# First v chunks in two column halves, earlier weight requests, sample chunks behind the zb chunks

### Which function is being tuned?

```python
h = rmsnorm(x) * norm_g
b, c, u, za, v, zb = split(h @ w_in)           # 1024 -> 6 * 512
cu = c * u
y_a = b * conv3([state_conv, cu]) * silu(za)   # 3 taps over time, by channel
mean = trailing means of [state_pool, v], windows 2/4/8/16, one for each 128 channels
y_b = ((mean - v) @ pool_w[group]) * pool_scale * silu(zb)
x = x + concat(y_a, y_b) @ w_out
y = rmsnorm(x) * final_g                       # and the new states of conv and pool
```

### What does the change do?

The v chunks 3 and 2 of block 0 are made in two halves of 256 tokens: the first half after the transposes of groups 0 and 1, the second after those of groups 2 and 3. The filling matmuls between the later transposes go. The gain is copied from PSUM by ScalarE and not by VectorE, and VectorE's order over groups 0 to 3 is another. Weight piece 0 is asked for ahead of the first root, and the others earlier too; x of the samples, the constants and the pool state wait for pieces 0 and 3. The chunks of the samples come behind all zb chunks of block 0. The pool weights lie in memory with the partition outermost, so that a partition is 2 KB in one piece.

```diff
...
     fg_d = din("fg", [128, D]).ap()
     win_d = din("w_in", [128, W_TOT]).ap()
     const_d = din("consts", [128, 16 + 8 * NS]).ap()
-    pw_d = din("pw", [4, 128, 128]).ap().rearrange("g c d -> c g d")
+    pw_d = din("pw", [128, 4 * 128]).ap()
     wout_d = din("w_out", [128, NKC * D]).ap()
     yp = dout("yp", [SEQ, D]).ap()
     ys_d = dout("ys", [NS * TPOS, D]).ap()
...
         GROUP = {0: (0, S), 1: (1,), 2: (2,), 3: (3,)}
         CHUNKS = []
         for b in range(4):
-            CHUNKS += [(x, "v", g) for x in GROUP[b] for g in GS_DOWN]
-            CHUNKS += [(x, "zb", g) for g in GS_DOWN for x in GROUP[b]]
+            CHUNKS += [(x, kind, g) for x in GROUP[b] for kind in ("v", "zb") for g in GS_DOWN]
             for j in range(4):
                 CHUNKS += [(x, kind, j) for kind in ("u", "c", "za", "b") for x in GROUP[b]]
         PLACE = {c: i for i, c in enumerate(CHUNKS)}
...
         pe_out = Count(sem("pe_out"), ALL_UNITS)
 
         a_sq = Count(sem("a_sq"), SQ)
+        a_g = Count(sem("a_g"), [0, 1])
         a_ev = Count(sem("a_ev"), SUBS[:9])
         a_ch = Count(sem("a_ch"), [c for c in CHUNKS if c[1] in ("v", "zb", "u", "za")])
         a_t1 = Count(sem("a_t1"), BJ)
 
         d_init = Count(sem("d_init"), ["zeros", "halo"])
         d_sc = Count(sem("d_sc"), ["in"])
-        d_g = Count(sem("d_g"), [0, 1])
         d_xs = Count(sem("d_xs"), HALVES + list(range(8, 16)))
         d_ev = Count(sem("d_ev"), range(4))
         d_ch = Count(sem("d_ch"), [c for c in CHUNKS if c[1] in ("c", "b")])
...
                 if place >= 4:
                     was = CHUNKS[place - 4]
                     pe.wait_ge(evac(was).sem, evac(was).n(was))
-                elif place < 2:
-                    pe.wait_ge(d_g.sem, d_g.n(place))
                 if kind == "v" and i < 2 and b in (1, 2, 3):
                     pe.wait_ge(d_th.sem, d_th.n(last_in_bank(b - 1, 1 - i)))
                 piece, off, width = W_TABLE[COLS[kind] + 128 * i]
...
                     ins = t.matmul(bank[:, 0:n], lhsT=w_in[:, off + kc * width:off + kc * width + 128],
                                    rhs=hT_of(b)[:, kc, 0:n], start=(kc == 0), stop=(kc == NKC - 1))
                 ins.then_inc(pe_ch.up(c), 1)
+
+            def first_columns(g, h):
+
+                c = (0, "v", g)
+                piece, off, width = W_TABLE[COL_V + 128 * g]
+                pe.wait_ge(m_w[piece], 16)
+                pe.wait_ge(a_g.sem, a_g.n(PLACE[c]))
+                pe.wait_ge(d_xs.sem, d_xs.n((0, 1)))
+                pe.wait_ge(a_ev.sem, a_ev.n(2 * h + 1))
+                pe.wait_ge(d_ev.sem, d_ev.n(2 * h + 1))
+                cs = slice(256 * h, 256 * h + 256)
+                for kc in range(NKC):
+                    ins = t.matmul(pP[PLACE[c]][:, cs], lhsT=w_in[:, off + kc * width:off + kc * width + 128],
+                                   rhs=hT[0][:, kc, cs], start=(kc == 0), stop=(kc == NKC - 1))
+                if h == 1:
+                    ins.then_inc(pe_ch.up(c), 1)
 
             def pool_map(b, g):
                 pe.wait_ge(d_pl.sem, d_pl.n((b, g)))
...
             keep_busy(3)
             first_transposes(1)
             keep_busy(4)
+            first_columns(3, 0)
+            first_columns(2, 0)
             first_transposes(2)
-            keep_busy(4)
             first_transposes(3)
+            first_columns(3, 1)
+            first_columns(2, 1)
+            for g in (1, 0):
+                project(0, "v", g)
             for g in GS_DOWN:
-                project(0, "v", g)
-                if g == 1:
+                if g == 0:
                     transposes(16, 0)
+                project(0, "zb", g)
             for g in GS_DOWN:
                 project(S, "v", g)
             for g in GS_DOWN:
-                project(0, "zb", g)
                 project(S, "zb", g)
             for j in range(4):
                 project(0, "u", j)
...
                 t.activation(out=junk[0:m, :], in_=src[0:m, :], func=AF.Square,
                              accum_out=dst[0:m, gs:gs + 1]).then_inc(a_sq.up((kind, gs)), 1)
 
+            def take_gain(i):
+                act.wait_ge(pe_g.sem, pe_g.n(i))
+                if i == 1:
+                    act.wait_ge(d_xs.sem, d_xs.n((0, 1)))
+                t.activation(out=gb[:, i * 512:(i + 1) * 512], in_=pP[i][:, :], func=AF.Copy).then_inc(a_g.up(i), 1)
+
             def first_evacuate(gs):
                 act.wait_ge(pe_tr.sem, pe_tr.n((gs, 0)))
                 t.activation(out=hT[0][:, 0:4, gs * 128:(gs + 1) * 128], in_=first_bank(gs, 0),
...
             act.wait_ge(p_id.sem, p_id.n("neghalf"))
             t.activation(out=junk[:, 0:1], in_=neghalf[:, 0:1], func=AF.Silu).then_inc(a_sq.up("warm"), 1)
             square("x", 0)
+            take_gain(0)
             square("x", 1)
+            take_gain(1)
             square("x", 2)
             first_evacuate(0)
             square("x", 3)
             first_evacuate(1)
             first_evacuate(2)
             first_evacuate(3)
+            for g in GS_DOWN:
+                take_v(0, g)
             square("x", 16)
             for g in GS_DOWN:
-                take_v(0, g)
-                if g == 1:
+                if g == 0:
                     evacuate(16)
+                take_zb(0, g)
             for g in GS_DOWN:
                 take_v(S, g)
             for g in GS_DOWN:
-                take_zb(0, g)
                 take_zb(S, g)
             for j in range(4):
                 take_u(0, j)
...
 
             def first_normalise(gs):
                 dve.wait_ge(p_rx.sem, p_rx.n(gs))
-                dve.wait_ge(d_g.sem, d_g.n(1))
                 if gs >= 2:
                     dve.wait_ge(pe_tr.sem, pe_tr.n((gs - 2, 1)))
                 for h in range(2):
                     cs = slice(h * 512, (h + 1) * 512)
+                    if (gs, h) == (0, 1):
+                        dve.wait_ge(pe_g.sem, pe_g.n(h))
+                    else:
+                        dve.wait_ge(a_g.sem, a_g.n(h))
                     t.scalar_tensor_tensor(out=xsb[gs % 2][:, cs], in0=xt[gs][:, cs], scalar=rx[:, gs:gs + 1],
-                                           in1=gb[:, cs], op0=ALU.mult,
+                                           in1=pP[1][:, :] if (gs, h) == (0, 1) else gb[:, cs], op0=ALU.mult,
                                            op1=ALU.mult).then_inc(d_xs.up((gs, h)), 1)
 
             def first_evacuate(gs):
...
             for i in range(16):
                 ins = t.memset(invcnt[:, i:i + 1], 1.0 / (i + 1))
             ins.then_inc(d_init.up("halo"), 1)
-            for i in range(2):
-                dve.wait_ge(pe_g.sem, pe_g.n(i))
-                t.tensor_copy(out=gb[:, i * 512:(i + 1) * 512], in_=pP[i][:, :]).then_inc(d_g.up(i), 1)
             first_normalise(0)
-            for gs in range(3):
-                first_normalise(gs + 1)
-                first_evacuate(gs)
+            first_normalise(1)
+            first_evacuate(0)
+            first_evacuate(1)
+            first_normalise(2)
+            first_normalise(3)
+            first_evacuate(2)
             first_evacuate(3)
             normalise(16, 0)
             dve.wait_ge(m_const, 16)
...
             t.affine_select(out=ident_bf[:], in_=ident_bf[:], compare_op=ALU.not_equal, fill=1.0, base=0,
                             pattern=[[-1, 128]], channel_multiplier=1).then_inc(p_id.up("bf"), 1)
             pool.wait_ge(p_id.sem, p_id.n("neghalf"))
+            w_piece(0)
             rstd("x", 0)
-            w_piece(0)
+            w_piece(1)
+            w_piece(2)
             rstd("x", 1)
-            w_piece(1)
+            w_piece(3)
             rstd("x", 2)
-            w_piece(2)
-            w_piece(3)
+            w_piece(4)
             rstd("x", 3)
-            w_piece(4)
             w_piece(5)
             w_piece(6)
-            t.dma_start(out=pw[:], in_=pw_d).then_inc(m_pw, 16)
-            rstd("x", 16)
+            t.dma_start(out=pw[:].rearrange("p g d -> p (g d)"), in_=pw_d).then_inc(m_pw, 16)
             w_piece(7)
             w_piece(8)
             w_piece(9)
+            rstd("x", 16)
             for g in GS_DOWN:
                 window_sums(0, g)
             w_out_half(0)
...
                 t.dma_start(out=dst, in_=xtile(gs)[0:m, :]).then_inc(m_ys if gs == 16 else m_y[gs % NXS], 16)
 
             t.dma_start(out=gain_row, in_=ng_d).then_inc(m_g, 16)
-            for gs in (0, 1, 2, 3, 16):
+            for gs in range(4):
                 load_x(gs)
+            sp.wait_ge(m_w[0], 16)
+            load_x(16)
             t.dma_start(out=consts[:], in_=const_d).then_inc(m_const, 16)
+            sp.wait_ge(m_w[3], 16)
             t.dma_start(out=v_ext_s[:, :, 0:240], in_=sp_d).then_inc(m_sp, 16)
             sp.wait_ge(m_w[6], 16)
             load_x(4)
...
     fg = np.ascontiguousarray(np.broadcast_to(np.asarray(final_g, f), (128, D)))
```

(2 more changed lines are left out.)

### What does the profiler show before the change?

The page is one execution under the profiler, slowest core; times in us unless marked ns, Lnnn a source line. Parts: engine busy times, 40 slices in busy tenths (PEclk is TensorE's granted clock), DMA queues, the critical chain, the costliest instruction groups (busy, mean ns, idle before and its releaser), DMA issues.

```text
span 266.4 us, 4385 instructions; the slowest of 8 cores (264.9 to 266.4 us)
## 1 busy us (share of the span) xinstructions
PE 251.3 (94%) x1348; PEld 116.2 (44%) x1348; DVE 164.2 (62%) x271; ACT 96.7 (36%) x179; POOL 93.9 (35%) x139
## 2 busy tenths in 40 slices
PE   6869998999998999999999999999999999999980
PEld 2234554555444444444444444444444444444430
DVE  1662576566895734788867527888766327656473
ACT  2553332344244736143213452442134332222231
POOL 1579875002113398611012588110023980000121
PEclk9999999999999999999999999999999999999996
DMA  5999999999900886122202870222213200000033
GB/s 125 251 201 163 170 166 202 205 204 209 204 26 0 316 265 176 35 46 41 39 0 118 271 241 6 39 42 43 39 76 142 104 0 0 0 0 3 1 157 157
DMA packets 18424, 29.88 MB, mean 112 GB/s; under 512 B 11361, under 2 KB 12513, under 8 KB 17634
## 3 DMA queue, kind: packets, MB, share of 16 engines
q1 hardware_dynamic: 16146, 21.09, 26.4%
q0 software_dynamic: 2256, 8.52, 19.2%
HBM read 26.78 MB, written 9.24 MB: 135 GB/s over the span
## 4 chain that ended last, share of the span: by engine, by line
PE 78%; DMA 13%; DVE 2%; issue 2%; ACT 1%; POOL 1%; SPq 1%; POOLq 0%; ACTq 0%; DVEq 0%
PE pP L400 56%; PE pO L441 11%; PE pP L441 10%; DMA w_in_bf<-w_in 9%; DMA xt<-xp 4%; PE pW L410 1%; ACT junk L527 1%; PE pT L373 1%; DVE xt L752 1%; DVE xsb L666 0%; DVE xt L759 0%; SPq L936 0%; POOL rx L850 0%; ACT hT L540 0%; DVE xsb L676 0%
## 5 line engine op out<-in xcount | busy, mean ns | idle before, releaser
L400 PE MATMUL pP<-hT,w_in_bf 128*128 128x512 bf16 x768 | 171.8, 379 | 1.7 <-DMA w_in_bf<-w_in 1.0
L400 PEld LDWEIGHTS pP<-hT,w_in_bf 128*128 128x128 bf16 x768 | 73.8, 98 | 88.0 <-issue 2.3
L527 ACT ACTIVATE junk<-xt 128x1024 bf16<-128x1024 f32 x32 | 33.8, 1056 | 49.6 <-DVE xt L752 42.0
L847 POOL TENSOR_SCALAR rh<-ssh 128x1 f32<-128x1 f32 (+1 forms) x17 | 4.2, 245 | 98.4 <-ACT junk L527 98.4
L593 ACT ACTIVATE A<-cu_ext,consts_sb 128x512 f32<-128x512 f32 x16 | 11.6, 724 | 52.2 <-DVE cu_ext L721 49.8
L441 PE MATMUL pP<-w_out_bf,mix 128*128 128x512 bf16 x128 | 29.3, 379 | 0.0
L441 PE MATMUL pO<-w_out_bf,mix 128*128 128x512 bf16 x128 | 29.2, 379 | 0.0
L759 DVE SCALAR_TENSOR_TENSOR xt<-xt,rh,fgb 128x1024 f32<-128x1024 f32 x16 | 21.8, 1360 | 5.9 <-POOL rh L850 5.9
L880 POOL TENSOR_TENSOR s2buf<-v_ext 128x526 f32<-128x526 f32 (+3 forms) x16 | 22.9, 1433 | 1.7
L847 POOL TENSOR_SCALAR rx<-ssx 128x1 f32<-128x1 f32 (+1 forms) x17 | 3.9, 227 | 55.6 <-ACT junk L527 55.3
L732 DVE SCALAR_TENSOR_TENSOR A<-cu_ext,consts_sb,A 128x512 f32<-128x512 f32 x16 | 12.0, 752 | 14.9 <-ACT A L593 14.9
(11 more groups left out here) (87 smaller groups left out, 213.2 us busy)
## 6 DMA issues: line engine op xcount, KB each, us to landing
xt<-xp SPq DMA_DIRECT2D x16, 512.0 KB, 6.6
yp<-xt SPq DMA_DIRECT2D x16, 512.0 KB, 2.7
w_in_bf<-w_in POOLq DMA_DIRECT2D x4, 1024.0 KB, 27.3
w_out_bf<-w_out POOLq DMA_DIRECT2D x2, 1024.0 KB, 34.5
w_in_bf<-w_in POOLq DMA_DIRECT2D x4, 256.0 KB, 7.6
w_in_bf<-w_in POOLq DMA_DIRECT2D x2, 512.0 KB, 10.3
fgb<-fg SPq DMA_DIRECT2D x1, 512.0 KB, 29.5
v_ext_s<-sp SPq DMA_DIRECT2D x1, 480.0 KB, 15.1
```

The costliest lines, as they stand in the source:

```text
L400: ins = t.matmul(bank[:, 0:n], lhsT=w_in[:, off + kc * width:off + kc * width + 128], rhs=hT_of(b)[:, kc, 0:n], start=(kc == 0), stop=(kc ...
L527: t.activation(out=junk[0:m, :], in_=src[0:m, :], func=AF.Square, accum_out=dst[0:m, gs:gs + 1]).then_inc(a_sq.up((kind, gs)), 1)
```

### How fast was the old version?

| | before |
|---|---|
| median of 3 runs | 269.17 us |
| profiled execution | 267.94 us |
| its span (slowest core) | 266.4 us |
| PE busy | 251.3 us (94%) |
| DVE busy | 164.2 us (62%) |
| ACT busy | 96.7 us (36%) |
| POOL busy | 93.9 us (35%) |
| chain that ended last: PE | 78% |
| chain that ended last: DMA | 13% |

### What happened to the run time?

Run time went up by 2.4%.

The changed kernel takes 276.0 us, the median of four runs, against 269.17 us; the ratio is 1.0241, with a 95% interval of 1.0218 to 1.0265. It is slower by 6.8 us.

What follows compares the result with a forecast made beforehand. The prediction took TensorE to bound the kernel from 19.08 us on, with one hole until weights land at 44.57 us; the 1.1 us start gain meets that landing, so 269.17 - 0.6 = 268.6 us, range 266.9 to 270.4 us.

Steps and rivals of the forecast that it cites:

- everything behind it is unchanged TensorE work: After the weights land at 44.57 us, TensorE's work stays the same, so the 0.6 us gain there reaches the end.
- The gain at the start: Column halves ahead of the last transposes: 1.8 us less 0.7 us, a net gain of 1.1 us in TensorE's queue.
- the 1.8 us forecast: Sixteen v-chunk matmuls of 256 columns, ahead of the last transposes, should take about 1.8 us, an estimate.
- The weights: Weight transfer a projection awaits until 44.57 us: asked for some 5 us earlier, it lands about 0.6 us earlier.
- The feared delay of the fourth x tile: Rival: three early weight pieces delay that tile about 3 us, the dense stretch starts later, 271 us; no own chance given.

### Why was the prediction wrong?

The prediction was 268.6 us, a small gain, in a range of 266.9 to 270.4 us, with a chance of 0.03 for slower by over 2%; measured were 276.0 us, slower by 2.4%.

**The main cause is a wait in GpSimd's queue, which the prediction did not cost.** GpSimd makes the window sums of the v chunks, and the root that scales a group, for which it needs ScalarE's square of that group. The root of the sample group stands ahead of the window sums in both kernels; before, it waited 0.89 us. The change moves ScalarE's square of that group behind the copies of the four v chunks, and the root behind the last weight request, directly ahead of the sums. GpSimd then stood 8.43 us for that square, until 28.56 us, and began the window sums at 29.43 us, 7.2 us later than before. VectorE, which takes the differences from those sums first, then copied the first c chunk at 46.80 us instead of 39.75 us; TensorE had no free bank and stood 4.9 us. With that one root moved behind the first window sums, and all else of the change left, the kernel took 269.6 us instead of 276.6 us (both with plain copies in place of the turning transfers of blocks 2 and 3; with the copies alone the changed kernel is at 1.022 of the kernel before, without them at 1.024). With the window sums held back in the kernel before, and nothing else but these copies, it took 277.0 us, and the kernel before itself, without the copies, 270.4 us beside it. The Trainium skill, in "TensorE: Matmul & The Clock Gate", section "Architectural detail: the array is 16× 32×32, not 1× 128×128", says that ScalarE, VectorE and GpSimd take their queues strictly first in, first out; the trace agrees, with v ready in SBUF at 23.10 us and the sum over it 6.3 us later.

**The step that failed was "everything behind it is unchanged TensorE work".** The matmuls behind the start are the same, but what frees their banks was not: the copy that frees the bank of the first c chunk began 7 us later. The gain was summed on TensorE's queue and the transfers alone, and the lines that the diff moves on GpSimd and ScalarE got no price.

**The stand cost more than its length.** After it the granted clock was 0.50, 1.2 GHz of 2.4, and 8 matmuls of 512 columns took 3.57 us instead of 1.89 us. With filling matmuls in the stand the clock stayed at 1.00 and the kernel, again with the plain copies, took 274.7 us instead of 276.6 us: 1.9 us of the loss are the clock's. The Trainium skill, in "TensorE: Matmul & The Clock Gate", section "Part 1: The HAM clock gate", says that half the rate is the default and that activity of TensorE releases it; the trace agrees in both runs. Block 0 has four pool maps (the matmuls with the pool weights). On the slowest core the first two are 16.0 us apart, 9.2 us before, and the account of that is 4.9 us of stand, less the 1.0 us of the weight wait that it replaced, plus 2.9 us; the two chunks behind the stand, at 3.57 and 2.94 us instead of 1.89 us each, make 2.7 us of these.

**The gain at the start was a loss.** A net gain of 1.1 us was forecast from making half of two v chunks ahead of the last transposes. The first pool map, behind the same matmuls in both kernels, came at 38.45 us in the median of the cores instead of 36.8 us. The second set of column halves took 1.91 us, close to the 1.8 us forecast, but the first set took 3.49 us on the slowest core. Ahead of it TensorE has no more filling matmuls (their results are never read) than the four that stood there before; it stood 2.5 us until ScalarE had copied group 1, and the clock was 0.57 in that stretch, below 1.00 on seven of eight cores (before: 1.00 on all). With the root moved the first pool map came at 38.35 us, and with ten more filling matmuls ahead of the first set as well at 37.2 us, so the clock took about 1.1 us of the 1.7. Even then the halves won nothing against the kernel before, whose first pool map came at 36.8 us.

**The weights were mis-sized on the good side.** The piece for which TensorE had waited 1.0 us was forecast to land 0.6 us earlier. The last of the x requests that SyncE holds back until that piece has landed ended at 42.6 us in the median of the cores, at 44.6 us before: 2 us earlier. TensorE's wait for them vanished, but it stood for VectorE in their place.

**The feared delay of the fourth x tile came, but it was not the loss.** The rival was that weights asked for early hold that tile back by about 3 us. Slowest core beside slowest core hides the delay: ScalarE begins the square of the tile at 14.29 us, before at 14.15 us. But that core of the kernel before was the last of its eight, and the forecast was worked out from its rows alone: its projections began at 19.08 us, those of the other seven at 17.1 to 18.3 us. In the median of the cores the square begins at 14.5 us instead of 12.1 us, on seven of eight cores at the end of a wait for the tile's transfer. A core near the median, first before, then changed:

```profile
12.34 1.06 ACT L527 ACTIVATE junk<-xt 128x1024 bf16<-128x1024 f32 x1 [0.23 <-DMA xt<-xp]
```

```profile
14.53 1.06 ACT L544 ACTIVATE junk<-xt 128x1024 bf16<-128x1024 f32 x1 [0.93 <-DMA xt<-xp]
```

On the slowest cores the first three weight requests are at 2.20 and 7.33 us (two) instead of 8.57, 11.58 and 13.86 us, which fits the rival; no run takes the early requests alone back, so this cause is not shown. With the root moved the tile is as late (14.8 us in the median) and the kernel took 269.6 us, so the 6.8 us came from a queue and not from the transfers. That the halves won nothing even at the full clock fits a late tile; no run separates that either.

### What carries over to other kernels?

When a diff moves a line on an engine that is off the critical path, list what stands behind it in that engine's queue, and follow the longest wait through to the bank or buffer that the critical engine needs next; here a root of two instructions (0.18 and 0.56 us) held back 14.7 us of sums. A weight request may go ahead of a root, but a wait on data that comes late may not go ahead of work that is ready. Wherever such a line makes TensorE stand for some microseconds, count the slower clock behind the stand too; and where new work has to wait for its input, keep TensorE filled until the input is there. Read a start from all cores: the slowest core of one run can be an outlier there.

### What did the runs show of the hardware?

GpSimd and VectorE took longer beside each other in the moved stretch: the scaling of the sample tile on VectorE took 2.01 us, begun while the first window sum ran, and 1.28 us in the kernel before beside weight requests. That first sum took 1.05 us, as before, but the next one, begun while the scaling ran, 1.86 us instead of 1.06 us. The Trainium skill, in "SBUF — State Buffer", section "Who interferes with whom", says that a VectorE instruction with two SBUF inputs and a GpSimd instruction that reads SBUF share a port pair, and that the order in which they were issued decides which one waits; the numbers fit that, and no run here isolates it.

The clock's fall differs by core in one and the same run. In the changed kernel one core kept 1.00 through the first stand, with a wait of 3.0 us, while another, with 2.4 us, fell to 0.57; so the length of the stand alone does not tell.
